# Three modulation vectors reach all partitions by transfers through the output's memory in place of one-row products

**Trace summary.** The page is one execution under the profiler, slowest core; times in us unless marked ns, Lnnn a source line. Parts: engine busy times, 40 slices in busy tenths (PEclk is TensorE's granted clock), DMA queues, the critical chain, the costliest instruction groups (busy, mean ns, idle before and its releaser), DMA issues.

```text
span 1297.9 us, 27127 instructions
## 1 busy us (share of the span) xinstructions
PE 1125.4 (87%) x10651; PEld 549.8 (42%) x10651; DVE 369.0 (28%) x887; ACT 257.6 (20%) x552; POOL 45.8 (4%) x114
## 2 busy tenths in 40 slices
PE   4999989999999796688999799997696987889996
PEld 1887767875444232132434224342132431324342
DVE  1467677744411121021212012121011210212123
ACT  1216854202111110011111111111011110111112
POOL 3000001023000000000000000000000000000000
PEclk9999999999998998898999999999898998979998
DMA  9976535573799999999999997899999999999996
GB/s 372 329 261 243 211 123 188 178 273 134 313 393 426 424 428 424 425 426 428 416 383 425 424 425 294 362 426 424 423 426 424 426 426 425 425 427 418 376 426 254
DMA packets 60512, 468.94 MB, mean 361 GB/s; under 512 B 5470, under 2 KB 6728, under 8 KB 24568
## 3 DMA queue, kind: packets, MB, share of 16 engines
q1 hardware_dynamic: 57760, 465.59, 87.1%
q10 hardware_dynamic: 2312, 1.72, 0.4%
q0 software_dynamic: 368, 0.57, 0.2%
HBM read 465.76 MB, written 2.10 MB: 360 GB/s over the span
## 4 chain that ended last, share of the span: by engine, by line
PE 60%; DMA 26%; DVE 5%; ACT 3%; SPq 3%; issue 2%; DVEq 0%; ACTq 0%
DMA store<-in_w_up_dram 23%; PE gate_ps L1104 21%; PE bank L1121 11%; PE y_ps L828 8%; PE y_ps L916 4%; PE y_ps L1067 4%; SPq L440 2%; PE y_ps L948 2%; PE bank L965 2%; DMA store<-in_w_in_dram 2%; PE gate_ps L1086 2%; DMA store<-in_w_ada_dram 2%; PE gate_ps L1094 1%; ACT L705 1%; PE bank L973 1%
## 5 line engine op out<-in xcount | busy, mean ns | idle before, releaser
L1104 PE MATMUL gate_ps<-store,mod_add 128*32 128x512 f32 x3392 | 419.7, 632 | 82.0 <-DMA store<-in_w_up_dram 82.0
L1104 PEld LDWEIGHTS gate_ps<-store,mod_add 128*32 128x32 f32 x3392 | 101.4, 112 | 318.7 <-issue 192.1
L1121 PE MATMUL bank<-store,mod_add 128*32 128x256 f32 x3392 | 199.0, 385 | 7.6 <-DMA store<-in_w_down_dram 7.5
L1549 DVE TENSOR_SCALAR mod_add<-gate_ps 128x256 f32<-128x256 f32 x53 | 22.5, 425 | 542.7 <-PE gate_ps L1104 542.7
L828 PE MATMUL y_ps<-store 128*128 128x256 f32 x656 | 148.5, 384 | 2.5 <-PE y_ps L828 1.2
L1121 PEld LDWEIGHTS bank<-store,mod_add 128*32 128x32 f32 x3392 | 104.7, 111 | 94.5 <-issue 21.6
L828 PEld LDWEIGHTS y_ps<-store 128*128 128x128 f32 x656 | 123.9, 192 | 23.7 <-issue 6.9
L705 ACT ACT_TABLE_LOAD x32 | 41.1, 1283 | 380.1 <-PE bank L973 380.1
L1086 PE MATMUL gate_ps<-ident,mod_add 128*128 128x128 f32 x170 | 38.7, 311 | 35.4 <-DVE mod_add L1558 35.4
L710 ACT ACTIVATE bd<-bank 128x256 f32<-128x256 f32 x53 | 20.3, 383 | 246.3 <-PE bank L1121 246.3
L1067 PE MATMUL y_ps<-bd,mod_add 32*128 32x256 f32 x864 | 64.4, 409 | 3.7 <-PE y_ps L1055 0.3
(11 more groups left out here) (328 smaller groups left out, 892.6 us busy)
## 6 DMA issues: line engine op xcount, KB each, us to landing
store<-in_w_up_dram SPq DMA_DIRECT2D x128, 2048.0 KB, 36.1
store<-in_w_down_dram SPq DMA_DIRECT2D x63, 2048.0 KB, 33.0
store<-in_w_ada_dram SPq DMA_DIRECT2D x12, 2048.0 KB, 12.7
store<-in_w_in_dram SPq DMA_DIRECT2D x10, 2048.0 KB, 9.5
store<-in_w_br_attn_dram SPq DMA_DIRECT2D x2, 2048.0 KB, 7.7
store<-in_w_br_lru_dram SPq DMA_DIRECT2D x2, 2048.0 KB, 8.0
store<-in_w_mix_out_dram SPq DMA_DIRECT2D x2, 2048.0 KB, 8.3
store<-in_w_down_dram SPq DMA_DIRECT2D x2, 1024.0 KB, 31.1
```

Of the source, the lines that this page charges most:

```text
L1104: ins = pe.matmul(hu[32 * c:32 * c + 32, :], xgT[:, k % 2, k // 2, :], ring[:, at, 512 * c:512 * c + 512], start=False, stop=(k == KT - 1) ...
L1121: ins = pe.matmul(dn[32 * r:32 * r + 32, 0:256], actT[:, P * b + 32 * q:P * b + 32 * q + 32], ring[:, at, D * b + 256 * r:D * b + 256 * r ...
L1549: v.tensor_scalar(in_rows(glu), hu_parts[:, 0, :, :], LIMIT, None, ALU.min).then_inc(glu_ready, 1)
```

**Timings so far.**

| | before |
|---|---|
| median of 3 runs | 1299.07 us (1297.58 to 1299.83) |
| the profiled execution | 1299.56 us, span 1297.9 us |
| PE (TensorE matmul) busy | 1125.4 us, 87% |
| DVE (VectorE) busy | 369.0 us, 28% |
| ACT (ScalarE) busy | 257.6 us, 20% |
| HBM read and written | 465.76 MB and 2.10 MB, 360 GB/s over the span |
| granted TensorE clock, mean | 0.956 of full speed |
| chain that ended last | PE 60%, DMA 26%, DVE 5%, ACT 3%, SyncE's queue 3% |

**Task.**

```python
mod = silu(c) @ w_ada + b_ada
shift1, scale1, gate1, shift2, scale2, gate2 = split(mod, 6)
u = rms_norm(x, g_pre_mix) * (1 + scale1) + shift1
y = token_mixer(u, ...)        # attention and a recurrent branch, each through its
                               # own square product, gated, summed, then @ w_mix_out
x = x + gate1 * rms_norm(y, g_post_mix)
u = rms_norm(x, g_pre_moe) * (1 + scale2) + shift2
y = moe_ffn(u, ...)            # top 4 of 32 experts
out = x + gate2 * rms_norm(y, g_post_moe)
```

**Modification.** The six products, the copies out of PSUM and their waits go. ScalarE's queue writes the three vectors as rows 0 to 2 of the output (two transfers), waits for them, and reads each row back with one transfer to all 128 partitions. The output's real values overwrite these rows later.

```diff
@@ gpsimd
-            g.wait_ge(spread_copied, 6)
+            g.wait_ge(rows_out, 16 * 2)
+            g.wait_ge(spread_in, 16 * 3)
             g.memset(ohgT, 0.0).then_inc(ohgT_ready, 1)
@@ scalar
             a.dma_start(w_router_sb, w_router.rearrange("l (k p) e -> (l p) k e", p=P)).then_inc(route_in, 16)
 
+            a.wait_ge(mod_vec, 3)
+            a.dma_start(out_rows[0:2, :].rearrange("s (a n) -> (s a) n", a=2), mod_add[0:P:32, 1, :]).then_inc(rows_out, 16)
+            a.dma_start(out_rows[2:3, :].rearrange("s (a n) -> (s a) n", a=2), mod_add[0:64:32, 2, :]).then_inc(rows_out, 16)
+            a.wait_ge(rows_out, 16 * 2)
             for n, dst in enumerate((gate1_b, shift2_b, scale2_b)):
-                a.wait_ge(spread_done, n // 2 + 1)
-                for cc in range(2):
-                    a.activation(dst[:, 512 * cc:512 * cc + 512], bank[2 + 2 * (n % 2) + cc][:, :], ACT.Copy)\
-                     .then_inc(spread_copied, 1)
-            a.wait_ge(mod_vec, 3)
+                if n == 1:
+                    a.wait_ge(br_done, KT)
+                a.dma_start(dst, out_rows[n:n + 1, :].to_broadcast([P, D])).then_inc(spread_in, 16)
             a.dma_start(b_down_y, b_down.rearrange("l e d -> (l e) d")).then_inc(b_down_in, 16)
@@ tensor
-            def spread(m, parts):
-                pe.wait_ge(mod_vec, m + 1)
-                for j in parts:
-                    ins = pe.matmul(bank[2 + j][:, :], ones[32 * j:32 * j + 1, :], mod_add[32 * j:32 * j + 1, m, :],
-                                    start=True, stop=True, tile_position=(32 * j, 0))
-                ins.then_inc(spread_done, 1)
-
             pe.wait_ge(hg_ready, 1)
-            spread(1, range(4))
             branch(L_LRU, geluT, KT)
-            pe.wait_ge(spread_copied, 4)
-            spread(2, range(2))
 
             pe.wait_ge(merged, KT)
             for cc in range(2):
                 landed(L_MIX + cc)
             for h in range(TH):
-                if h == 1:
-                    pe.wait_ge(spread_copied, 6)
@@ vector
-            v.wait_ge(spread_copied, 6)
+            v.wait_ge(spread_in, 16 * 3)
```

More of the change, by code:

```diff
@@ L273, in hybrid_block @@
         u2T_ready_v = sem("u2T_ready_v")
-        spread_done = sem("spread_done")
-        spread_copied = sem("spread_copied")
+        rows_out = sem("rows_out")
+        spread_in = sem("spread_in")
+        out_rows = out.rearrange("b s d -> (b s) d")
         sq1_ready = sem("sq1_ready")
```

**Forecast.** The prediction took TensorE alone to bound the kernel from 253 to 312 us, with routing and expert loads following; 1.15 + 0.4 = 1.5 us saved, transfers free, gave 1297.5 us (gain 0.12%), range 1295 to 1300.5 us.

**Outcome.** The kernel needs nearly the same time, 0.25% less.

| | before | after |
|---|---|---|
| median of 20 runs each | 1295.72 us (1293.22 to 1304.89) | 1293.67 us (1290.82 to 1297.36) |
| ratio of the means, 95% interval | | 0.9975 (0.9963 to 0.9986) |
| the profiled execution, span | 1299.56 us, 1297.9 us | 1292.83 us, 1291.1 us |
| PE busy | 1125.4 us | 1116.1 us |
| granted TensorE clock, mean | 0.956 | 0.959 |

The change makes the kernel faster, by 0.25% or 1295.7 x 0.0025 = 3.2 us (1.8 to 4.8 us by the interval). The medians alone lie 2.05 us apart. The three runs known before the prediction, with a median of 1299.07 us, were slower than most: 20 runs of the same kernel have their median 3.4 us lower.

The account below looks back on a forecast made before the run.

Parts of the forecast that it names:

- The first four products: Spreading products before the recurrent branch's product, holding TensorE from 253.04 to 254.19 us with nothing else awaited: 1.15 us saved.
- the last two: Spreading products before the w_mix_out product, 1.13 us; VectorE's last sum ends at 283.46 us, so about 0.4 us come back.
- The round trip through memory: Row writes landing at 262 to 268 us, three 512 KB reads at 275 to 285, before VectorE's first use at 291.87.
- The slower outcome that the prediction feared: Tiles land near 308 us, VectorE's chain about 6 us late, time about 1303.5 us; slower by over 0.2% had chance 0.14.
- its own limit of 298 us: Tiles landing by about 298 us cost nothing: VectorE's first-half work ended at 304.78 us, the w_mix_out product at 311.66.
- A microsecond saved here moves the whole expert loop forward by about one.: From 253 to 312 us TensorE alone carries the chain; routing and the experts' loads start only after that stage.
- The level: The whole kernel's forecast time, 1297.5 us, with a range from 1295 to 1300.5 us.
- the 0.2% within which the prediction held it most likely: Whole kernel's time change: within 0.2% had chance 0.66, faster by over 0.2% 0.2, slower by over 0.2% 0.14.

**Why the prediction missed, and which step of it.**

The prediction forecast 1297.5 us, a gain of 0.12%, from 1.5 us saved. The kernel is faster by 0.25% (0.14 to 0.37%), at 1293.67 us. The main cause is in two parts. One is the 1.56 us that the six one-row products cost in front of two large products, the recurrent branch's and the one with w_mix_out. The other, 2.4 us in the traces, lies in the routing stage, between the w_mix_out product and the first product with expert weights: TensorE ran at half clock there for 6.8 us in all three traces of the kernel before and in neither trace of the changed one (25.0 us against 22.6 us). Over all executions on record the mean granted clock is 0.9553 before (95) and 0.9580 after (32), which makes, as an estimate, 7.0 us less of half clock. With TensorE held idle for 1.45 us in the changed kernel, and no product put back, the half clock came back, the routing took 24.8 us, and the kernel's time was that of before, 1.0002 (0.9987 to 1.0016).

- **The first four products, 1.15 us, and the last two, of which only about 0.4 us were to come back because VectorE's last sum ends 0.5 us before the next product starts.** Right: 1.56 us measured against 1.5. With the six products alone put back into the changed kernel, without ScalarE's copies, the stretch up to the w_mix_out product grew by 1.40 us.
- **The round trip through memory is off the chain.** Right. The writes, put at 262 to 268 us, were done by 267.09, the reads, put at 275 to 285, landed near 280, and VectorE first used a tile at 291.43. With the three reads done twice VectorE waited 3.64 us and TensorE did not. The wait for the two writes, 13 us from 254.05 to 267.09, ended about when the router's load ahead of them on the queue landed (issued at 253.56, 14.4 us); that this load held them is likely, and no run moved it. A kernel can't skip this wait: the Trainium skill, "DMA: Bandwidth & Descriptors", section "Two DMAs through the same engine are not ordered", has it that a transfer that reads what an earlier one wrote must wait for that one's completion. No run here tried it otherwise. The slower outcome that the prediction feared, tiles that land at 308 us and VectorE about 6 us late by them, wasn't met. The 6 us don't follow from its own limit of 298 us for tiles that cost nothing, from which 308 is 10 us away, unless VectorE catches up in its own idle time (5.90 us in one piece before 298.02 us in the changed kernel).
- **"A microsecond saved here moves the whole expert loop forward by about one."** This is the step that failed. It took the length of the routing stage as fixed. From the first expert product on the rate is sound: with each of the six products issued four times that product came 10.2 us later and the kernel took 9.2 us more (5.7 to 12.8). But the 1.56 us saved brought the first expert product 3.85 us forward, because the routing became 2.36 us shorter. The trace of before had a sign of it, a granted clock of 0.86 between 312 and 336 us, and the prediction did not ask what that half clock was worth or whether a shift would miss it.
- **What the half clock costs.** It began at 320.11 us in the trace of before, on the router's products (3.40 us against 1.99) and on the filler products behind them, which only keep TensorE busy and took 4.13 us of the chain. At full clock the filler ends in the shadow of VectorE's work and isn't on the chain at all. TensorE had been busy 7.12 of the 8.45 us before the fall, and in the changed kernel 7.11 of the same 8.45 with no fall, so the stage's own work up to there doesn't tell the two apart. Nor does the moment at which the stage begins: at 311.66 to 311.93 us with the half clock, at 312.15 without it where TensorE was held idle for 0.7 us. The Trainium skill, "TensorE: Matmul & The Clock Gate", section "What's actually happening", says that a monitor of TensorE's activity sets the clock, and that its window runs freely and doesn't restart with the kernel, so that the same kernel meets it in another phase. The traces agree in part: the same work drew clock 0.50 in one kernel and 1.00 in the other, and the moment in the span doesn't decide it. But the three traces of before met the fall within 0.42 us of the same place (8.45 to 8.87 us into the routing), which a phase left to chance would not make one expect. The traces can't show the monitor itself.
- **The level.** The prediction started from 1299.07 us, the median of three runs; 20 runs give 1295.72. Taken from there, with the 1.5 us, it would have said 1294.2 us, so the measured 1293.67 us lies below the range's lower end of 1295 mostly for this reason, which is no merit or fault of the mechanism. The shorter routing, missed above, is what took the ratio, 0.9975, past the 0.2% within which the prediction held it most likely.

The half clock's part is shown in the traces, by the idle time and by the mean clock of all executions. Its share of the measured gain is less sure. A trace is one execution, and with 0.7 us of idle time the trace had none of it while the ratio was 0.9997 (0.9979 to 1.0015). The traces make the whole 3.85 us, the ratio of the means 3.2 and the medians 2.05. Why all three traces of before met it, and what decides whether a shifted stage does, is open.

**What to carry to other kernels.**

Before pricing a shift of a microsecond or two, look at the granted clock of every stage behind it: a stretch of half clock there can appear or go with the shift alone, and in the traces here it was worth more than the work removed (2.4 against 1.56 us). Filler products that keep TensorE busy were free at full clock here and became the chain at half (4.13 us of it). A gain that comes from missing such a stretch isn't owned: the next small edit can bring it back, so compare stage lengths over several traces, and the mean clock of every execution, before crediting a change with it.

**What the runs showed of the hardware.**

- Identical work in the routing stage (7.12 and 7.11 us busy in 8.45) was followed by a granted clock of 0.50 for 6.8 us in one kernel and 1.00 in the other, where 1.56 us less lay in front of the w_mix_out product.
- Across seven traces the clock fell 8.45 to 9.21 us into the routing and stayed low for 6.8 us (five traces), or 9.82 and 10.02 us into it and stayed low for 3.4 us (two); in three it didn't fall. The start of the stage in the span (309.06 to 322.08 us) didn't sort them.
- With the first four one-row products issued four times over the granted clock fell during them, 0.73 over the stretch 253.28 to 258.28 us; in no other trace did it fall there. They held TensorE busy for all of the 5.00 us:

```profile
253.28:258.28 5.00, 5.00 (x33) 2.09 (x33) 2.29 (x1) 0.12 (x1) 0.00 (x0) 0.73 0.78 252
```

- Two writes of 8 and 4 KB took 13 us to be done behind a 128 KB load on the same queue, which took 14.4 us itself, while the two 2 MB loads of w_mix_out on SyncE's queue took 8.5 us (median).
